# Gather from the raw residual: the norm's root moves into the choice matrix, its weights into the copy, and one weight slice into the freed place

### What does this kernel compute?

```python
def rms_norm(x, g):
    var = jnp.mean(x * x, axis=-1, keepdims=True)
    return x * lax.rsqrt(var + EPS) * g

h = h + (sigmoid(g_a) * attn + sigmoid(g_r) * rec) @ W_out
xn = rms_norm(h, norm_ffn_g)
logits = xn @ w_router + b_router
top_val, top_idx = lax.top_k(logits, 4)
gates = softmax(top_val)
# for each expert e, over the tokens xb that chose it:
hdn = xb @ w_up[e] + b_up[e]
x_glu, x_lin = minimum(hdn[:, :1024], 7), clip(hdn[:, 1024:], -7, 7)
yb = (x_glu * sigmoid(1.702 * x_glu) * (x_lin + 1)) @ w_down[e] + b_down[e]
h = h + (gate of the token for e) * yb
out = rms_norm(h, norm_final_g)[16:]
```

### What was edited?

The gather multiplies the raw residual `X`, and `xn2` is no longer made. The root of the norm (`rs2`, one number a token) enters the choice matrix, whose ones become that number; the norm's weights (`g8`, one number a column of the residual, which lies on a partition after the gather) are multiplied in when the gathered block is copied to `xeT`. The choice is made for each of the two token tiles by itself, each with its own count. For expert 0 two blocks are gathered first, and the others, three seeds and the second half of the counts are put between its up steps. The place of `xn2` takes the turned residual of the second tile, then the last up slice of expert 0 (`seventh`), and later the activations; the slot which that slice had holds a slice of expert 2 from the start. The broadcast `gffn` is not loaded; half units (1, 0) and (1, 4) of expert 1 are fetched at other points. The bias of the down projection is loaded earlier, as 128 rows of 256 columns in three pieces.

```diff
-HALVED = (0, 1, 2, 3, 4, 5, 10, 11)
-SECOND_HALVED = (7, 8, 9, 10, 11)
+HALVED = (0, 1, 2, 4, 5, 10, 11)
+SECOND_HALVED = (6, 7, 8, 9, 10, 11)
...
 
         UNIT = SPAN * SLOT
         LATE = SPARE + 4 * UNIT
-        xn2 = view(TT * D, LATE).rearrange("p (i d) -> p i d", i=TT)
-        sqx = xn2
-        gfin = xn2[:, 0, :]
+        sqx = view(TT * D, LATE).rearrange("p (i d) -> p i d", i=TT)
         X = view(TT * D, LATE + 2048).rearrange("p (i d) -> p i d", i=TT)
-        hg = view(512, LATE + 2048)
-        hl = view(512, LATE + 2560)
-        sg = view(512, LATE + 3072)
-        actT = view(512, LATE + 3584).rearrange("p (j t) -> p j t", j=4)
-        y = view(512, LATE + 3584)
+        gfin = X[:, 0, :]
+        seventh = view(SLOT, LATE)
+        hg = view(512, LATE)
+        hl = view(512, LATE + 512)
+        sg = view(512, LATE + 1024)
+        actT = view(512, LATE + 1536).rearrange("p (j t) -> p j t", j=4)
+        y = view(512, LATE + 1536)
...
-        pick = view(TT * P, LATE + 6016).rearrange("p (i u t) -> p i u t", i=TT, u=2)
+        pick = [view(P, LATE + 6016 + P * (1 - i)).rearrange("p (u t) -> p u t", u=2) for i in range(TT)]
...
-        gpickT2 = view(TT * P, LATE + 3072).rearrange("p (i t) -> p i t", i=TT)
-        gffn = view(D, SPARE + 2 * UNIT)
-        topless = view(TT * (TOP_K + E), SPARE + 2 * UNIT + D).rearrange("p (i e) -> p i e", i=TT)
+        gpickT2 = view(TT * P, LATE + 1024).rearrange("p (i t) -> p i t", i=TT)
+        hT2 = view(KT * P, LATE).rearrange("p (k t) -> p k t", k=KT)
+        BDN = ((0, ca[:, LATE_CA:LATE_CA + 144]), (144, vec[:, 0:80]), (224, view(32, 0)))
+        g8 = vec[:, VEC_AT["norm_ffn_g"]:VEC_AT["norm_ffn_g"] + KT].rearrange("p (k a) -> p k a", a=1)
         late_ca = CA["mask"][0]
+        topless = ca[:, late_ca:late_ca + TT * (TOP_K + E)].rearrange("p (i e) -> p i e", i=TT)
...
             for c in range(6):
                 spe.wait_ge(weights_used, M0 - SLOTS + SPAN * (c + 1))
-                fetch(0, c)
+                if c == 3:
+                    fetch_half(0, 3, 0)
+                    spe.dma_start(RING[3][:, SLOT:2 * SLOT], w_exp[2, 1, :, UNIT + SLOT:UNIT + 2 * SLOT]).then_inc(ahead_in, 16)
+                else:
+                    fetch(0, c)
+                if c == 2:
+                    fetch_half(1, 0, 0)
             fetch_half(1, 5, 1)
             spe.wait_ge(recT_done, 4)
...
-            fetch(1, 0)
+            fetch_half(1, 0, 1)
             fetch_half(1, 1, 0)
             spe.wait_ge(product_done, 1)
             fetch_half(1, 1, 1)
+            spe.wait_ge(product_done, 2)
+            fetch_half(1, 4, 0)
             spe.wait_ge(product_done, 3)
             fetch_half(1, 5, 0)
             for h in range(4):
                 spe.wait_ge(weights_used, M0 - 4 + h + 1)
                 fetch_half(1, 2 + h // SPAN, h % SPAN)
             fetch_half(1, 4, 1)
-            spe.wait_ge(xn2_ready, TT + 1)
-            fetch_half(1, 4, 0)
+            spe.wait_ge(h_sumsq, TT + 1)
+            spe.wait_ge(logT_done, TT)
+            spe.dma_start(seventh, w_exp[0, 1, :, UNIT + SLOT:UNIT + 2 * SLOT]).then_inc(seventh_in, 16)
 
             for n in range(2, 8):
                 for c in range(UNITS_E):
                     r = UNITS_E * (n % 2) + c
                     used = M0 + PER_EXPERT * (n - 2) + SPAN * c
-                    if n < 4 and r in HALVED:
+                    if n == 2 and c == 3:
+                        spe.wait_ge(weights_used, used + 1)
+                        fetch_half(n, c, 0)
...
-            pe.wait_ge(wr_ready, 1)
-            router(0)
-            turn_h(1, 1)
+            pe.wait_ge(wr_ready, 2)
+            router(0, hT)
+            turn_last()
             fold(0)
-
-
-            def up_bias(par):
-                for q in range(4):
+            router(1, hT2)
+            nc.tensor.matmul(ps[:, 5, 0:192], ident, X[:, 0, 0:192], start=True, stop=True)
+            fold(1)
...
             seed(0, 0)
-            router(1)
-            seed(0, 1)
-            fold(1)
-            seed(1, 0)
             pe.wait_ge(mask_ready, 1)
-            nc.tensor.matmul(ps[:, 2, 0:E], upper, selm[:, 0, :], start=True, stop=True)
-            nc.tensor.matmul(ps[:, 2, E:2 * E], ones, selm[:, 0, :], start=True, stop=False, skip_group_check=True)
+            nc.tensor.matmul(ps[:, 7, 0:E], upper, selm[:, 0, :], start=True, stop=True).then_inc(pos_done, 1)
+            nc.tensor.matmul(ps[:, 2, 0:E], ones, selm[:, 0, :], start=True, stop=False)
             pe.wait_ge(mask_ready, 2)
-            nc.tensor.matmul(ps[:, 2, E:2 * E], upper, selm[:, 1, :], start=False, stop=True, skip_group_check=True)\
-              .then_inc(pos_done, 1)
-            nc.tensor.matmul(ps[:, 3, 0:E], ones, selm[:, 0, :], start=True, stop=False)
-            nc.tensor.matmul(ps[:, 3, 0:E], ones, selm[:, 1, :], start=False, stop=True).then_inc(pos_done, 1)
-            pe.wait_ge(sel0_ready, 1)
-            pe.wait_ge(logits_read, 1)
-            up_bias(0)
-
-
-
-            def gather(h, bank):
-                for j in range(4):
+            nc.tensor.matmul(ps[:, 2, 0:E], upper, selm[:, 1, :], start=False, stop=True).then_inc(pos_done, 1)
+            up_bias(0, 0, 2)
+
+
+
+            def gather(h, bank, lo=0):
+                for j in range(lo, 4):
                     for i in range(TT):
-                        ins = nc.tensor.matmul(ps[:, bank, P * j:P * j + P], xn2[:, i, P * (4 * h + j):P * (4 * h + j) + P],
-                                               pick[:, i, :, :], start=(i == 0), stop=(i == TT - 1))
+                        ins = nc.tensor.matmul(ps[:, bank, P * j:P * j + P], X[:, i, P * (4 * h + j):P * (4 * h + j) + P],
+                                               pick[i], start=(i == 0), stop=(i == TT - 1))
+                return ins
+
+            def gather_first(i):
+
+                for j in range(2):
+                    ins = nc.tensor.matmul(ps[:, 6 + j, 0:P], X[:, i, P * j:P * j + P], pick[i],
+                                           start=(i == 0), stop=(i == TT - 1))
                 return ins
...
+                    wk = wu[:, k % SPAN, :]
+                    if own_last and k == KT - 1:
+                        pe.wait_ge(seventh_in, 16)
+                        wk = seventh
...
-            pe.wait_ge(xn2_ready, TT)
+            pe.wait_ge(pick_ready, 1)
+            gather_first(0)
             pe.wait_ge(pick_ready, 2)
-            pe.wait_ge(counts_read, 1)
-            gather(0, 3).then_inc(gather_done, 1)
-            seed(1, 1).then_inc(seeded, 1)
+            gather_first(1).then_inc(gather_head, 1)
+            pe.wait_ge(logits_read, 1)
+            up_bias(0, 2, 4)
 
             def first_start(k):
-                if k % 4 == 0:
-                    pe.wait_ge(xeT_ready, k // 4 + 1)
+                if k == 0:
+                    pe.wait_ge(xeT_head, 1)
+                if k == 2:
+                    pe.wait_ge(xeT_ready, 1)
+                if k == 4:
+                    pe.wait_ge(xeT_ready, 2)
 
             def first_between(k):
+                if k == 0:
+                    gather(0, 3, 2).then_inc(gather_done, 1)
+                    nc.tensor.matmul(ps[:, 7, 0:E], ones, selm[:, 0, :], start=True, stop=False)
+                    nc.tensor.matmul(ps[:, 7, 0:E], ones, selm[:, 1, :], start=False, stop=True).then_inc(pos_done, 1)
                 if k == 1:
-                    pe.wait_ge(xn2_ready, TT + 1)
                     gather(1, 2).then_inc(gather_done, 1)
+                if k == 2:
+                    seed(1, 0)
+                if k == 3:
+                    seed(0, 1)
+                if k == 6:
+                    pe.wait_ge(counts_read, 1)
+                    seed(1, 1)
                 if k == 4:
                     pe.wait_ge(gate_ready, 1)
                     for i in range(TT):
                         ins = nc.tensor.transpose(ps[:, 2, P * i:P * i + P], gate[:, i, 0:P], ident)
                     ins.then_inc(gateT_done, 1)
 
-            up(0, alone(0), first_start, first_between)
+            up(0, alone(0), first_start, first_between, own_last=True)
             pe.wait_ge(y_ready, 1)
-            pe.wait_ge(bdn_in, 32)
-            for i in range(TT):
-                for c in range(2):
-                    nc.tensor.matmul(ps[:, 4 + 2 * i + c, :], gpickT[CAP * c:CAP * c + E, i, :], y[CAP * c:CAP * c + E, :],
-                                     start=False, stop=True, skip_group_check=True)
+            pe.wait_ge(bdn_in, 16 * len(BDN))
+            for odd_quarter in range(2):
+                for q in (odd_quarter, 2 + odd_quarter):
+                    for i in range(TT):
+                        for o, rows in BDN:
+                            a = 256 * odd_quarter + o
+                            w = rows.shape[1]
+                            ins = nc.tensor.matmul(ps[:, 4 + 2 * i + q // 2, a:a + w], gpickT[E * q:E * q + E, i, :],
```

(183 more changed lines are left out.)

5 lines of the change are left out of this document (1 added, 4 removed).

### What did one profiled run look like?

How to read it: one execution, slowest core, us unless ns; L and a number is a source line. 1 busy time by engine, 2 the same in 40 slices (tenths; PEclk the granted TensorE clock), 3 DMA queues, 4 the chain that set the end, 5 groups by cost and what they waited for, 6 DMA issues and landing times.

```text
span 1151.0 us, 13042 instructions
## 1 busy us (share of the span) xinstructions
PE 1119.9 (97%) x5448; PEld 495.2 (43%) x5448; DVE 279.5 (24%) x573; ACT 186.6 (16%) x398; POOL 0.2 (0%) x4
## 2 busy tenths in 40 slices
PE   9999999999999999999999999999999989999987
PEld 7778884453434343434333333334333423333422
DVE  5557658561111111112111111111111111111112
ACT  2366610021101010101111010101010101010102
POOL 0000000000000000000000000000000000000000
PEclk9999999999999999999999999999999999999999
DMA  9932345699999999999999999999999999999996
GB/s 337 420 139 104 121 144 224 271 422 400 428 433 429 430 429 437 430 431 433 434 427 435 434 435 427 435 434 435 427 435 434 435 427 435 434 426 429 428 428 286
DMA packets 31460, 442.64 MB, mean 385 GB/s; under 512 B 4736, under 2 KB 5248, under 8 KB 8896
## 3 DMA queue, kind: packets, MB, share of 16 engines
q1 hardware_dynamic: 28224, 438.37, 90.1%
q10 hardware_dynamic: 3200, 3.75, 1.0%
HBM read 441.06 MB, written 1.05 MB: 384 GB/s over the span
## 4 chain that ended last, share of the span: by engine, by line
PE 84%; DMA 12%; ACT 2%; DVE 1%; another core or an unknown queue 0%; issue 0%; SPq 0%; ACTq 0%; DVEq 0%
PE ps L1039 34%; PE ps L1058 17%; DMA work<-in_w_exp_dram 7%; PE ps L639 7%; PE ps L854 6%; PE ps L1026 5%; PE ps L1014 5%; DMA ring<-in_w_exp_dram 4%; PE ps L985 2%; PE ps L870 1%; ACT work L1497 1%; PE ps L1048 1%; PE ps L1020 1%; PE ps L724 1%; DMA ring<-in_w_mix_dram 1%; PE ps L677 0%
## 5 line engine op out<-in xcount | busy, mean ns | idle before, releaser
L1039 PE MATMUL ps<-ring,work 128*64 128x512 f32 x1536 | 344.3, 599 | 11.2 <-DMA ring<-in_w_exp_dram 11.2
L1039 PEld LDWEIGHTS ps<-ring,work 128*64 128x64 f32 x1536 | 109.8, 138 | 229.9 <-issue 219.3
L2085 DVE TENSOR_SCALAR work<-ps 128x512 f32<-128x512 f32 x32 | 22.1, 692 | 724.4 <-PE ps L1039 724.4
L1039 PE MATMUL ps<-work 128*64 128x512 f32 x512 | 115.8, 595 | 1.9 <-DMA work<-in_w_exp_dram 1.9
L1058 PE MATMUL ps<-ring,work 128*64 128x512 f32 x512 | 113.8, 595 | 4.0 <-ACT work L1497 3.8
L1058 PE MATMUL ps<-work 128*64 128x512 f32 x504 | 112.5, 596 | 4.4 <-ACT work L1497 3.8
L639 PE MATMUL ps<-work,ring 128*128 128x256 f32 (+1 forms) x432 | 97.9, 385 | 0.0
L639 PEld LDWEIGHTS ps<-work,ring 128*128 128x128 f32 x432 | 81.3, 190 | 14.2 <-issue 1.0
L1039 PEld LDWEIGHTS ps<-work 128*64 128x64 f32 x512 | 35.2, 137 | 77.9 <-issue 73.6
L1026 PE MATMUL ps<-work 64*128 64x512 f32 x256 | 67.5, 627 | 0.0
L1058 PEld LDWEIGHTS ps<-ring,work 128*64 128x64 f32 x512 | 35.3, 137 | 72.0 <-issue 63.0
(11 more groups left out here) (300 smaller groups left out, 644.8 us busy)
## 6 DMA issues: line engine op xcount, KB each, us to landing
ring<-in_w_exp_dram SPq DMA_DIRECT2D x40, 4096.0 KB, 41.3
work<-in_w_exp_dram SPq DMA_DIRECT2D x20, 4096.0 KB, 41.2
ring<-in_w_exp_dram SPq DMA_DIRECT2D x38, 2048.0 KB, 17.5
work<-in_w_exp_dram SPq DMA_DIRECT2D x17, 2048.0 KB, 17.9
ring<-in_w_mix_dram SPq DMA_DIRECT2D x28, 1024.0 KB, 8.8
ring<-in_w_exp_dram SPq DMA_DIRECT2D x20, 1024.0 KB, 8.9
work<-in_w_exp_dram SPq DMA_DIRECT2D x13, 1024.0 KB, 13.0
ring<-in_w_mix_dram SPq DMA_DIRECT2D x8, 256.0 KB, 13.5
```

Of the source, the lines that this page charges most:

```text
L1039: ins = nc.tensor.matmul(ps[CAP * c:CAP * c + CAP, b, :], xeT[:, k, CAP * (u % 2):CAP * (u % 2) + CAP], wu[:, k % SPAN, 512 * q:512 * q + ...
L2085: V.tensor_scalar(hg, ps[:, 0, :], LIMIT, None, ALU.min).then_inc(glu_ready, 1)
```

### What were the times without the change?

| | us |
|---|---|
| median of 3 runs | 1153.27 (1152.82 to 1153.81) |
| the profiled execution's own time | 1152.91 |
| its span in the trace | 1151.0 |
| TensorE (PE) busy in the span | 1119.9 (97%) |
| VectorE (DVE) busy | 279.5 (24%) |
| ScalarE (ACT) busy | 186.6 (16%) |
| bytes by DMA | 442.64 MB, mean 385 GB/s |

### What did the forecast say?

The prediction took weight loads, not TensorE, to bound the kernel from about 220 us on. It summed 2.4 + 1.2 - 0.5 = 3.1 us off 1153.27, forecasting 1150.1 us, range 1148.0 to 1152.6.

### Faster or slower?

New time over old: 1.0103, so slower.

The changed kernel takes 1165.29 us (median, 1164.67 to 1166.17), the kernel before 1153.35 us beside it: 1.0103 times as long, 95% interval 1.009 to 1.0116, or 11.9 us slower. The profiled execution took 1164.1 us, its span is 1162.3 us. TensorE is busy for 1125.1 us, 5.2 us more than before.

A forecast was written before the change was run, and what follows sets the result against it.

The forecast's parts named there:

- the full stretch: From about 220 us on, DMA engines full at 433 GB/s; the end was to move by the bytes taken out of it.
- The megabyte loaded in the hole: Empty queues from 205 to 210 us take 1.05 MB, half of expert 1's first unit; claimed worth 2.4 us.
- the strongest way to no gain: Queues run dry just before expert 0 frees its first slot, short bias rows eat the rest; time stays 1153.2 us.
- The extra place taken by the last up slice of expert 0: Place freed by the normalised residual; lets a slice of expert 2 go ahead; no separate size given.
- The 1.2 us for the dropped broadcast: The 0.52 MB load of norm_ffn_g, issued at 226.90 us into full queues, goes away: 1.2 us gained.
- the 0.5 us for short bias rows: Down projection's bias comes in 384 short rows instead of 64 long ones, same bytes; 0.5 us allowed as cost.
- The condition: Queues mustn't run dry before expert 0 frees slots; its start, 256.02 us before, estimated about 3 us sooner, enough.
- put behind: Three seeds moved behind expert 0's start, two gathered blocks instead of four ahead: start estimated about 3 us sooner.
- the copies and choices of every pair of experts: Eight gather copies of 0.28 us per pair cost ScalarE about 1 us, within TensorE's slack of 3 in 60.
- A chance of 0.06 for slower: Whole kernel: chances given were faster 0.64, same 0.30, slower 0.06.

### Why was the prediction wrong?

The main cause is that expert 0's first down step comes 8.4 us later, and with it the first free place behind those of its up steps. Until that step only 32 slots of weights can be loaded, those that have a place from the start and those that the up steps free. The changed kernel has loaded them at about 279 us, and its loads stand still until 287 us. That time is not won back, since the loads set the pace of nearly all that follows. With the bias matmuls taken out and the seeds put behind the down steps, the place came free 0.8 us sooner than before the change, and of the 11.9 us only 2.7 were left. In the kernel before, nine idle matmuls at the same point moved the release by 8.2 us and cost 7.7 us.

- The prediction said that the kernel is bound by its weight loads from 220 us on, and that TensorE's work late in the kernel is hidden. That reading holds in the long stretch (in the changed kernel TensorE is busy for 59.02 of 60 us early and 55.89 late, at 431 GB/s in both). The step from there to "the end moves by the bytes taken out of the full stretch, and hardly by work taken off TensorE" failed. Loads that run at the full rate still need places, and TensorE frees them. Where all places are filled, work on TensorE costs nearly its full length: 7.7 us for a release 8.2 us later. That the same work costs nothing where loads are well ahead was not tried on TensorE.
- The megabyte loaded in the hole, put at 2.4 us, was worth nothing at the end. The load alone, put into the kernel before, carried 0.95 MB more in that stretch and gave 0.9998 times the time (0.9988 to 1.0008): the queues only ran dry sooner, just before expert 0 freed its first slot, which is what the prediction named as the strongest way to no gain. In the changed kernel the lead was there and was lost: by the DMA records of the traces its loads are 2.7 us ahead of those of the kernel before at 262 us in the latter (with 378 MB still to move), and 8.0 us behind after the hole (with 370 MB). The extra place taken by the last up slice of expert 0 made no difference either: without it the changed kernel took 1165.25 us, with it 1165.29.
- The 1.2 us for the dropped broadcast and the 0.5 us for short bias rows concern bytes ahead of a load that waits for a place, so by the same argument they could not show. Neither was tried alone.
- The condition was asked at the wrong point. The prediction checked that the queues don't run dry before expert 0 frees its first slot, by the time at which expert 0 starts. That start came 1.5 us sooner, not 3, and the queues held there (420 GB/s from 256 to 260 us). They ran dry at the next release, that of the first down step. The pieces taken out from ahead of the start (two gathered blocks, three seeds, counts) had been put between the start and the down steps: the stretch of the up steps grew from 16.6 to 21.8 us, which the prediction passed over as "put behind".
- The bias of the down projection was judged by its loads alone. Its matmuls went from 4 to 24, narrower ones, for the same 2048 columns: 1.91 us became 5.26, and what follows took 1.3 us more, as the clock fell. The greater number could have been read from the diff. Without them the changed kernel took 1157.88 us.
- That the copies and choices of every pair of experts cost nothing was right: alone in the kernel before they left 1153.51 us.

A chance of 0.06 for slower was far too low for a change that adds work to TensorE just ahead of a release of places.

What stays open is the rest of 2.7 us (1.5 to 3.7). In the stretch from 320 to 1120 us the loads of all four kernels with the change's code run at 430 or 431 GB/s, those of the kernel before and of the three built on it at 432. The DMA records (one execution of each kernel) size this better. From 345 to 10 MB still to move, the four lose another 2.0 to 2.1 us against the kernel before, and the three built on it differ by at most 0.1. With the bias matmuls out and the seeds late, the loads were only 0.2 us behind at the first of these points: there the loss at the places is gone, and most of the rest, 2.1 of 2.7 us, lies in the stretch. It is no wait for places either. From 400 to 1100 us a packet of 32 KB took 1217.2 ns on the mean in all four, and 1214.8 or 1214.9 ns in the others, one of 16 KB 615.2 to 615.4 against 613.0 to 613.3 ns; over those 700 us, with 7680 and about 3040 such packets on 16 engines, that makes 1.6 us (an estimate from these numbers). Why each transfer is slower isn't known. The work per pair isn't the cause, since it kept 432 GB/s. Other places of the activations in SBUF and of the tensors in HBM come with the change; neither was tried apart.

The Trainium skill, page "Perfetto Trace Analysis", section "Optimization Strategy", says that bubbles on the engine that should be saturated can mean that there isn't enough SBUF for the next tile. It speaks of a gap that repeats; the trace shows a single one, of about 8 us, which the places explain.

### What carries over to other kernels?

Before counting a load moved ahead as won, count the places: list what may be loaded before each release, and find the release at which all of them are filled. There the instruction that releases the place is on the critical path, though its engine shows slack on average, and a lead that the loads had won is lost again while they wait; work taken from ahead of one release and put ahead of the next is not gone. A DMA share of 1.00 doesn't tell how near the queues are to running dry; the times from one DMA issue to the next, beside what was issued and moved by then, do.

### What did the runs show of the hardware?

The granted clock of TensorE fell although TensorE showed as busy. Windows of the changed kernel (us, length, busy time of TensorE, its weight loads, VectorE, ScalarE and GpSimd, then the granted clock, the DMA share and GB/s):

```profile
278.00:280.00 2.00, 1.94 (x17) 1.83 (x16) 1.12 (x2) 0.00 (x0) 0.00 (x0) 1.00 0.58 246
280.00:282.00 2.00, 1.94 (x20) 1.66 (x18) 0.00 (x0) 0.00 (x0) 0.00 (x0) 0.96 0.00 0
282.00:284.00 2.00, 2.00 (x9) 0.30 (x8) 0.77 (x3) 0.38 (x1) 0.00 (x0) 0.50 0.00 0
284.00:286.00 2.00, 1.95 (x12) 1.06 (x10) 0.00 (x0) 0.77 (x2) 0.00 (x0) 0.69 0.00 0
```

Ahead of the fall to 0.50, the lower level of 1.2 GHz, TensorE had run the 24 bias matmuls, of 32 rows and 32 to 144 columns, with a busy share of 0.97. Without them the clock stayed at 1.00, though TensorE was busy for only 2.46 of 4 us there. The Trainium skill, page "TensorE: Matmul & The Clock Gate", Part 1, has this gate pass 4 or 8 of every 8 pulses, and never 5, 6 or 7; the 0.50 from 282 to 284 us agrees, and 0.69 fits two microseconds that hold both. The eight passes behind cost 0.9 us more at the lower level.

The price of the narrow matmuls goes with their number more than with their columns. The 24 run as 48 passes, each with a weight load ahead of it: passes of 80 and of 32 columns alike follow each other by 0.09 us (276.65, 276.83 and 277.01 us, two each), and from 276.4 to 281.6 us the weight loads were busy for 4.89 of 5.20 us. The 4 matmuls of before are 8 passes of 512 columns, with weight loads busy for 0.67 of 1.90 us (272.6 to 274.5 us).
